# Two neighbouring weight blocks as one transfer of 16 KB rows in a streamed encoder block

## The edit

Blocks with index 112 to 227 of the ring (the 113th to the 228th) form 58 pairs. A pair stands in a new input `wide`, 128 rows of 16 KB that lie 16,896 bytes apart, and comes in one transfer into two adjacent slots: four pairs of slots of `raw`, or the two of `late`. Both blocks share the semaphore of the first slot. The issue waits until both blocks that held the slots are used up.

```diff
+PAIRED = (112, 228)
+SECOND = {RING[n]: RING[n + 1] for n in range(*PAIRED, 2)}
+WIDE = {b: i for i, b in enumerate(SECOND)}
-STREAM = [b for b in RING if b != KR_BLOCK]
+STREAM = [b for b in RING if b != KR_BLOCK and b not in RING[slice(*PAIRED)]]
...
+PAIR_SLOTS = ((0, 1), (2, 3), (4, 5), (6, 7), (XS_SLOT + 1, XS_SLOT + 2))
 for _b in RING:
-    _s = SLOT[_b] = min(_free, key=lambda s: (_free[s], s))
+    if _b in SECOND:
+        _two = min(PAIR_SLOTS, key=lambda t: max(_free[s] for s in t))
+        _s, _first = _two[0], _b
+    elif _b in SECOND.values():
+        _s = _two[1]
+    else:
+        _s = min(_free, key=lambda s: (_free[s], s))
+    SLOT[_b] = _s
     assert _free[_s] <= ENTERS[_b], (_b, _s)
...
+    if _b in SECOND.values():
+        LOADED[_b] = LOADED[_first]
+    else:
+        _count[_s] += 1
+        LOADED[_b] = _s, 16 * _count[_s]
...
+        def loaded_of(b):
+            s, count = LOADED[b]
+            return raw_in[s], count
...
                         ahead = RING[n - window]
-                        sp.wait_ge(raw_in[SLOT[ahead]], raw_loads(ahead))
+                        sp.wait_ge(*loaded_of(ahead))
                         break
                 before, s = HELD_BEFORE[b], SLOT[b]
+                if b in SECOND:
+                    both = (raw[:, s:s + 2, :] if s < RAW else late[:, 0:2, :]).rearrange("p a f -> p (a f)")
+                    for held in (before, HELD_BEFORE[SECOND[b]]):
+                        sp.wait_ge(unit_used, LAST_UNIT_OF[held])
+                    sp.dma_start(both, wide[WIDE[b]][:, 0:2 * BLOCK]).then_inc(raw_in[s], 16)
+                    return
...
             for b in RING[2:]:
-                load(b)
+                if b not in SECOND.values():
+                    load(b)
...
+    wide = np.zeros((len(WIDE), P, 2 * BLOCK + GAP), np.float32)
+    wide[:, :, 0:2 * BLOCK] = np.stack([np.concatenate([blocks[b], blocks[SECOND[b]]], axis=1) for b in WIDE])
```

More of the change, by code:

```diff
@@ L164 @@
            PROB_SLOT: FIRST["yb", 0] + 2, SQ_SLOT: _kv_end + 1, RES_SLOT: END["gb", 1], **{XS_SLOT + i: _kv_end for i in range(LATE)}}
-SLOT, HELD_BEFORE, HELD = {}, {}, {}
+PAIR_SLOTS = ((0, 1), (2, 3), (4, 5), (6, 7), (XS_SLOT + 1, XS_SLOT + 2))
+SLOT, HELD_BEFORE, LOADED = {}, {}, {}
 _free, _last, _count = dict(FREE_AT), {}, [0] * SLOTS
 for _b in RING:
-    _s = SLOT[_b] = min(_free, key=lambda s: (_free[s], s))
+    if _b in SECOND:
[6 more added lines that the diff above has]
+    SLOT[_b] = _s
     assert _free[_s] <= ENTERS[_b], (_b, _s)
-    _count[_s] += 1
-    HELD_BEFORE[_b], HELD[_b] = _last.get(_s), _count[_s]
+    HELD_BEFORE[_b] = _last.get(_s)
     _last[_s] = _b
+    if _b in SECOND.values():
[3 more added lines that the diff above has]
+        LOADED[_b] = _s, 16 * _count[_s]
     if _s == RES_SLOT:
@@ L212, in unit_of_split, with build @@
     return [u for u, k in SPLITS.items() if k == n][0]
-def raw_loads(b):
-    return 16 * HELD[b]
-def build(nc, stream, kr_block, x, x_own, p_own, gains, mats, rows_cols, out):
+def build(nc, stream, wide, kr_block, x, x_own, p_own, gains, mats, rows_cols, out):
     with ExitStack() as ctx:
@@ L401, in raw_half @@
             b, h = UNITS[u]
-            loaded = (half_in[HALVED.index(b)], 16) if b in HALVED and h == 0 else (raw_in[SLOT[b]], raw_loads(b))
+            loaded = (half_in[HALVED.index(b)], 16) if b in HALVED and h == 0 else loaded_of(b)
             return raw_at(b)[:, h * UNIT:(h + 1) * UNIT], *loaded
@@ L746, in _ @@
                 b = ("wk", i, 0)
-                pe.wait_ge(raw_in[SLOT[b]], raw_loads(b))
+                pe.wait_ge(*loaded_of(b))
                 wk.append(raw_at(b))
@@ L1554, in _ @@
             nc.gpsimd.memset(pe_t[:], 0.0).then_inc(zeroed, 1)
-INPUTS = ["stream", "kr_block", "x", "x_own", "p_own", "gains", "mats", "rows_cols"]
+INPUTS = ["stream", "wide", "kr_block", "x", "x_own", "p_own", "gains", "mats", "rows_cols"]
 def rotary_order(d):
@@ L1654, in weight_stream @@
     spaced[:, :, 0:BLOCK] = np.stack([blocks[b] for b in STREAM])
-    return spaced, kr_block
+    wide = np.zeros((len(WIDE), P, 2 * BLOCK + GAP), np.float32)
+    wide[:, :, 0:2 * BLOCK] = np.stack([np.concatenate([blocks[b], blocks[SECOND[b]]], axis=1) for b in WIDE])
+    return spaced, wide, kr_block
 def turned(x):
@@ L1674 @@
                             for k in tiles], axis=1)
-    stream, kr_block = weight_stream(a)
-    same = {"stream": stream, "kr_block": kr_block, "gains": gains, "mats": matrices()}
+    stream, wide, kr_block = weight_stream(a)
+    same = {"stream": stream, "wide": wide, "kr_block": kr_block, "gains": gains, "mats": matrices()}
     maps = []
```

## The program it belongs to

```python
u = rmsnorm(h, g_mix); z = u @ w_in          # q k v | c_q c_kv k_rope | gate_A gate_B
ya = attention_A(q, k, v) @ w_a_out           # grouped heads, 2-D rotary
yb = attention_B(c_q, c_kv, k_rope) @ w_b_out # latent attention
h = h + (sigmoid(ga) * ya + sigmoid(gb) * yb) @ w_o
g_, u_ = split(rmsnorm(h, g_ffn) @ w_gate_up) # 2048 x 11264
h = h + (silu(g_) * u_) @ w_down              # 5632 x 2048
e = rmsnorm(p @ w_ple_proj, g_ple_post)
h = h + sigmoid(rmsnorm(h, g_ple) @ w_ple_gate) * e
return rmsnorm(h, g_final)                    # float32, 512 tokens of 2048
```

## The kernel as it stood

| | |
|---|---|
| time, median of 3 runs | 787.85 us (787.3 to 789.41) |
| the profiled execution's own time | 787.46 us |
| its span, slowest of 8 cores | 785.9 us (782.7 to 785.9) |
| TensorE busy | 624.2 us, 79% of the span |
| VectorE, ScalarE busy | 128.3 us, 106.9 us |
| moved by DMA | 259.48 MB, mean 330 GB/s |
| the weights' queue | 37008 packets, 96.9% of 16 engines' span |
| chain that ended last | PE 39%, DMA 34%, SPq 23% |

### One profiled run, no edit

One profiled execution on the slowest core, in us unless ns is written; L12 is line 12 of the kernel. 1 busy time (PEld: TensorE's weight loads), 2 busy tenths in 40 slices (PEclk: granted clock), 3 DMA queues, 4 the chain that ended last, 5 costly groups with the idle time before them and its releaser, 6 DMA issues.

```text
span 785.9 us, 8103 instructions; the slowest of 8 cores (782.7 to 785.9 us)
## 1 busy us (share of the span) xinstructions
PE 624.2 (79%) x2901; PEld 272.0 (35%) x2901; DVE 128.3 (16%) x217; ACT 106.9 (14%) x181; POOL 10.7 (1%) x18
## 2 busy tenths in 40 slices
PE   7999999999999999996677766666666666666664
PEld 6745655555345653331122211111111111211233
DVE  4843174340311011100000000000000000000112
ACT  4722221202422120110011000000000000000111
POOL 0120000000000000000000000000000000000000
PEclk9999999999999999999999999999999999999998
DMA  8999999999999989999999999999999999999994
GB/s 255 337 342 337 339 334 331 335 319 338 341 346 345 330 279 336 342 341 349 321 337 342 345 337 335 339 342 344 337 341 339 341 340 333 344 339 338 322 336 181
DMA packets 37476, 259.48 MB, mean 330 GB/s; under 512 B 4288, under 2 KB 4672, under 8 KB 6976
## 3 DMA queue, kind: packets, MB, share of 16 engines
q1 hardware_dynamic: 37008, 258.15, 96.9%
q10 hardware_dynamic: 432, 0.83, 0.3%
HBM read 258.44 MB, written 0.52 MB: 330 GB/s over the span
## 4 chain that ended last, share of the span: by engine, by line
PE 39%; DMA 34%; SPq 23%; issue 1%; ACT 1%; DVE 1%; DVEq 0%; ACTq 0%
SPq L504 23%; PE ps L557 19%; DMA raw<-stream 11%; DMA prob_slot<-stream 6%; DMA sq_slot<-stream 4%; PE ps L626 3%; PE ps L627 3%; PE ps L628 3%; DMA work<-stream 3%; PE ps L815 2%; DMA ckv_t<-x 2%; PE ps L789 2%; DMA late<-stream 2%; DMA ckv<-stream 2%; DMA x<-stream 2%
## 5 line engine op out<-in xcount | busy, mean ns | idle before, releaser
L557 PE MATMUL ps<-raw,h_f 128*64 128x512 f32 x320 | 78.8, 611 | 33.1 <-DMA raw<-stream 33.0
L557 PE MATMUL ps<-raw,x_g 128*64 128x512 f32 x304 | 69.8, 599 | 0.0
L557 PE MATMUL ps<-raw,h_act 128*64 128x512 f32 x160 | 39.1, 602 | 20.3 <-DMA raw<-stream 20.3
L557 PEld LDWEIGHTS ps<-raw,h_f 128*64 128x64 f32 x320 | 22.5, 139 | 85.0 <-issue 84.9
L1493 DVE SCALAR_TENSOR_TENSOR g_work<-ps,rstd_wo,g_work 128x256 f32<-128x256 f32 x11 | 5.3, 484 | 203.9 <-ACT g_work L1165 203.9
L557 PEld LDWEIGHTS ps<-raw,x_g 128*64 128x64 f32 x304 | 20.1, 136 | 41.0 <-issue 40.9
L1165 ACT ACTIVATE g_work<-ps,rstd_wo 128x256 f32<-128x256 f32 x11 | 5.2, 475 | 213.2 <-PE ps L557 213.1
L626 PE MATMUL ps<-xs,w_split 128*128 128x512 f32 x64 | 26.1, 409 | 3.3 <-DVE xs L1280 2.0
L626 PE MATMUL ps<-xs,w_hi 128*128 128x512 f32 x64 | 26.1, 408 | 1.8 <-DVE w_lo L1217 1.8
L557 PEld LDWEIGHTS ps<-raw,h_act 128*64 128x64 f32 x160 | 11.2, 136 | 46.7 <-issue 46.7
L983 ACT ACTIVATE scratch<-res 128x512 f32<-128x512 f32 x4 | 2.5, 630 | 176.2 <-DVE res L1473 149.1
(11 more groups left out here) (322 smaller groups left out, 735.6 us busy)
## 6 DMA issues: line engine op xcount, KB each, us to landing
raw<-stream SPq DMA_DIRECT2D x129, 1024.0 KB, 20.6
late<-stream SPq DMA_DIRECT2D x18, 1024.0 KB, 27.2
own_slot<-stream SPq DMA_DIRECT2D x13, 1024.0 KB, 20.4
w_slot<-stream SPq DMA_DIRECT2D x10, 1024.0 KB, 24.9
sq_slot<-stream SPq DMA_DIRECT2D x9, 1024.0 KB, 29.9
tab<-stream SPq DMA_DIRECT2D x9, 1024.0 KB, 23.9
work<-stream SPq DMA_DIRECT2D x9, 1024.0 KB, 26.6
x<-stream SPq DMA_DIRECT2D x8, 1024.0 KB, 30.2
```

Source lines behind the costliest of these rows:

```text
L557: last = mm(acc(c)[rows, :], stationary[:, kt, :], weights[:, k * N:(k + 1) * N], start=j == 0, stop=j == units_of(c) - 1)
```

## Forecast, written ahead of the run

The prediction took the load of the weights, 16 DMA engines at 339 GB/s, to bound the kernel. From 787.9 us it took off 6 us for longer packets, giving 782 us, range 767 to 791.

## Measured

The edit hardly moved the run time (+0.27%).

| | before | changed |
|---|---|---|
| time, median | 788.13 us (7 runs) | 790.5 us (7 runs) |
| ratio, 95% interval | | 1.0027 [1.0017, 1.0037] |
| span of the profiled core | 785.9 us | 788.8 us |
| mean granted TensorE clock, by core | 0.989 to 0.997 | 0.949 to 0.956 |
| packets of the weights' queue | 37008 | 28656 |

The change makes the kernel 0.27% slower. Measured again on two other chips, each time beside its own runs of the kernel before, the same kernel gave 1.0012 [1.0003, 1.0021] and 1.0043 [1.0029, 1.0056]. One run of 832.91 us, in which one die ran at a lower clock, is left out of the ratio.

The account below looks back on a forecast made before the run.

Parts of the forecast that it names:

- Bound by the transfers: From 380 to 680 us the weights' load bounds the kernel: DMA engines busy 0.99 to 1.00 at 339 GB/s.
- The gain from longer packets: In the 116 paired blocks, 16 KB packets reach at most 359 GB/s, 20 us off; about 6 us expected.
- memory shared by eight streaming cores: Opposite case for the paired blocks: shared memory sets 339 GB/s whatever the packet, so nothing comes off.
- Slots and later release: On pairs TensorE starts up to 3.1 us later; ten blocks of slots should suffice for six to seven in flight.
- The strongest way to slower: Paced part, 23 pairs: two blocks left in flight for three, engines idle 0.5 us a pair, 12 us; slower 0.14.

## Looking back

### Why the prediction was wrong

**The main cause.** The kernel became 0.27% slower (790.5 us for 788.13, ratio 1.0027 [1.0017, 1.0037]) for two reasons. The packets of 16 KB brought almost no rate: 340.9 GB/s for 338.7 where the stream is not paced, and with pairs there alone the kernel took 0.9996 [0.9987, 1.0004] of its time before. And fetching pairs in the paced part, the last 60 of the 242 blocks, where each issue waits until an earlier transfer has landed, cost 2.2 us: with pairs only there the ratio was 1.003 [1.0018, 1.0042]. It is not the long packets that cost it: with each pair fetched by two transfers of 8 KB rows the kernel was still 1.0022 [1.0005, 1.004].

**Bound by the transfers: right.** The prediction said that only the rate of the weight transfers counts. The DMA share stayed at 1.00 outside two dips, and the time went with the DMA rate: 0.69 MB a core less moved from 340 to 760 us is 2.0 us at 339 GB/s.

**The gain from longer packets: this step failed.** The prediction drew a line through 215 ns for a 4 KB packet, read in the first 18 us, and 387 ns for 8 KB, got 43 ns fixed and 359 GB/s at 16 KB, up to 20 us, and counted on 6 us. Two things were wrong with it. The 304 to 306 GB/s of the start are not what 4 KB rows do in the stream: with the same blocks fetched in 4 KB rows the kernel streamed at 328 GB/s and was 1.0188 [1.0174, 1.0201] of its time, so 4 KB cost 200 ns and the same line would have left 13 ns fixed and 344 GB/s, some 5 us at most. And from 8 KB on the line does not hold, since another limit takes over. It shows where the neighbouring core of the pair has idle DMA engines: in windows of 5 us a core moved 373 GB/s on average where the neighbour's share was under 0.8 (12 windows of all profiles) and 337 where both had theirs at 0.95 or more (7102 windows); with 8 KB packets one reached 423 while the core beside it moved 224. Engines that can pass 8 KB packets at 423 GB/s aren't held at 339 by their fixed part. In place of the 6 us in the forecast, pairs before the paced part alone brought nothing that can be told from zero, at most 1.0 us by the interval. The prediction had named this case, memory shared by eight streaming cores, and had given it too little weight. The Trainium skill, "HBM Reference", section "Specifications (TRN2)", says that the two cores of a pair share a domain's bandwidth, about 358 GB/s for each with both streaming and about 425 GB/s for one alone. The trace agrees in kind, with a lower share: with both cores streaming, stretches of 40 us and more stayed at or below 344 GB/s a core, and 423 was seen only with the neighbour at 224. By itself that single window proves little, as a core with a streaming neighbour at 324 also reached 403 for 5 us; the means of 373 and 337 carry the reading.

**Slots and later release: right that they cost nothing.** The prediction said that TensorE starts later on a pair and that ten blocks of slots suffice. A transfer of two blocks landed 25.5 us after its issue, eight blocks in flight, and the ten blocks of pair slots kept the share at 1.00 in the unpaced part.

**The strongest way to slower: right place, wrong size and form.** The prediction named the paced part, with two blocks left in flight for three, at 0.5 us for each of 23 pairs, 12 us. It left this out of its sum, and that term is what the kernel paid, at 2.2 us. In the first pair of profiles the steady paced stretch lost little (337.2 for 338.8 GB/s from 620 to 720 us, 0.45 us); on another chip it ran at 334 to 335 GB/s with paced pairs, after 339 to 340 in the stretch before the pacing. The rest was lost at its two ends: where the pacing sets in, 330.1 for 341.4 GB/s from 570 to 620 us, 1.7 us, and where the pairs end, 319.2 for 331.5 from 720 to 760 us, 1.4 us. Two blocks in flight are not too few by themselves: single transfers paced to leave two ran at 0.9992 [0.9983, 1.0001]. With pairs the wait is for a whole pair, and at the end of the pairs it leaves a single block in flight. With that one wait eased the ratio was 1.0021 [1.0007, 1.0035] beside 1.0043 [1.0029, 1.0056] on the same chip; the intervals overlap, so the share of this wait isn't shown. With that wait eased and the pairs paced by six blocks instead of four it was 0.9995 [0.9984, 1.0005], where four-block pacing with 8 KB rows on the same chip gave 1.0022.

**What the prediction left out: the clock.** TensorE now works in bursts of two blocks with gaps mostly of 2 to 3 us, where it had bursts of one block with gaps mostly of 0.5 to 1.7 us, and the mean granted clock of the cores fell from 0.99 to 0.95, in the paired part to about 0.9; the matmuls on `raw` and `h_f` averaged 645 ns for 611. It did not show in the time: the kernel paced by six had a lower clock yet, 0.887 to 0.929 by core, and no loss.

**What stays open.** Why the rate dips where the pacing sets in: some cores' engines run out of work (share 0.69 to 0.75 on core 0), others move 315 to 330 GB/s at a full share for some 20 us. It comes with pairs before or behind the border and not with single transfers, and on one chip the changed kernel nearly lacked it (338.2 GB/s) and lost least, 1.0012. That the 16 engines drift apart would fit: on core 0 a quarter of their time was idle while two whole pairs were still in flight. But no run shows them one by one, nor why pairs should do it more. The dips and the time don't always go together: with pairs in the unpaced part alone the rate dipped where the pacing sets in (327.0 GB/s), with pacing by six at the end of the pairs (314.5 GB/s), and neither kernel lost time. And a gain of about 0.4% in rate from 16 KB packets (340.9 for 338.7 GB/s in the first pair of profiles; on the other chips 338.6 and 339.6 for 338.0, 342.7 for 341.0, 339.0 and 339.6 for 338.6), 1 us over 230 us, has the same sign each time and can be neither shown in the time nor excluded.

### What to carry to other kernels

Ask what limits the transfer rate before making packets longer: look for short windows in which the neighbouring core pauses, more than one, and if the rate then rises with the same packets, the packets were not the limit. Don't take a packet's cost from the start of a kernel; try it in the stream. A larger transfer also makes every wait on it coarser, so a pacing counted in blocks has to be counted anew, above all where large and small transfers meet.

### What the hardware showed that was not expected

With all eight cores streaming, rows of 4, 8 and 16 KB moved at 328, 338 and 339 to 340 GB/s a core on one chip; on another, 8 and 16 KB rows moved at 341 and 343. So the chip makes more of a difference than the step from 8 to 16 KB. With its neighbour's DMA engines busy for less than 0.8 of the time a core moved 373 GB/s for 337, and once 423. With bursts of TensorE of two blocks and gaps mostly of 2 to 3 us the mean granted clock fell from 0.99 to 0.95 although the busy share rose from 79% to 81%; in a stream bound by DMA this cost nothing. Single transfers paced so that two instead of three are left in flight streamed at 341 GB/s up to 760 us, with no change of the time that can be told from zero; the kernel before fell to 331.5 there, but on another chip, so the pacing isn't shown to be the reason.
